# Strassen block products in the last FFN of the first block, and a later split of retention values

**Trace summary.** How to read it: one execution, slowest core, us unless ns; L and a number is a source line. 1 busy time by engine, 2 the same in 40 slices (tenths; PEclk the granted TensorE clock), 3 DMA queues, 4 the chain that set the end, 5 groups by cost and what they waited for, 6 DMA issues and landing times.

```text
span 1978.2 us, 35134 instructions
## 1 busy us (share of the span) xinstructions
PE 1964.9 (99%) x14528; PEld 1854.4 (94%) x14528; DVE 1359.9 (69%) x1420; ACT 1058.8 (54%) x1124; POOL 53.8 (3%) x49
## 2 busy tenths in 40 slices
PE   9999999999999999999999999999999999999998
PEld 8999989999999999899999988999998988999997
DVE  7556665755675576776556674578887675578987
ACT  6544755544454447654444675546555674645553
POOL 2000000100010000010000000000000000000000
PEclk9999999999999999999999999999999999999999
DMA  8554544455555554335554553564554544554553
GB/s 311 192 191 176 185 171 149 171 188 187 190 200 191 191 174 167 128 134 217 190 185 176 181 191 137 207 232 150 216 200 156 198 157 167 204 209 174 202 191 106
DMA packets 52905, 363.14 MB, mean 184 GB/s; under 512 B 5960, under 2 KB 7120, under 8 KB 9808
## 3 DMA queue, kind: packets, MB, share of 16 engines
q1 hardware_dynamic: 51200, 352.99, 49.6%
q0 software_dynamic: 1616, 8.86, 1.2%
HBM read 360.76 MB, written 1.06 MB: 183 GB/s over the span
## 4 chain that ended last, share of the span: by engine, by line
PE 96%; DVE 2%; ACT 1%; issue 1%; DMA 0%; SPq 0%; DVEq 0%
PE ps L316 21%; PE ps L317 21%; PE ps L318 21%; PE ps L359 4%; PE ps L361 4%; PE ps L360 4%; PE ps L739 1%; PE ps L738 1%; PE ps L737 1%; PE ps L622 1%; PE ps L620 1%; PE ps L621 1%; PE ps L1207 1%; PE ps L607 1%; PE ps L601 1%; PE ps L600 1%
## 5 line engine op out<-in xcount | busy, mean ns | idle before, releaser
L267 DVE TENSOR_TENSOR wlo<-raw,whi 128x2048 fp32r<-128x2048 f32 x301 | 694.4, 2310 | 312.4 <-ACT whi L262 311.5
L316 PE MATMUL ps<-in_hi,whi 128*128 128x256 f32 x3104 | 872.0, 281 | 1.2 <-DVE in_lo L1009 1.2
L317 PE MATMUL ps<-in_lo,whi 128*128 128x256 f32 x3104 | 867.0, 279 | 0.0
L318 PE MATMUL ps<-in_hi,wlo 128*128 128x256 f32 x3104 | 866.7, 279 | 0.0
L262 ACT ACTIVATE whi<-raw 128x2048 fp32r<-128x2048 f32 x304 | 580.1, 1912 | 171.9 <-PE ps L318 118.4
L316 PEld LDWEIGHTS ps<-in_hi,whi 128*128 128x128 f32 x3104 | 583.4, 188 | 5.3 <-DVE wlo L296 1.4
L317 PEld LDWEIGHTS ps<-in_lo,whi 128*128 128x128 f32 x3104 | 583.4, 188 | 2.7 <-issue 0.2
L318 PEld LDWEIGHTS ps<-in_hi,wlo 128*128 128x128 f32 x3104 | 583.6, 188 | 0.0
L316 PE MATMUL ps<-h_hi,whi 128*128 128x256 f32 x524 | 145.0, 277 | 0.1
L317 PE MATMUL ps<-h_lo,whi 128*128 128x256 f32 x524 | 144.8, 276 | 0.0
L318 PE MATMUL ps<-h_hi,wlo 128*128 128x256 f32 x524 | 144.8, 276 | 0.0
(11 more groups left out here) (409 smaller groups left out, 2499.9 us busy)
## 6 DMA issues: line engine op xcount, KB each, us to landing
raw<-in_slots SPq DMA_DIRECT2D x330, 1024.0 KB, 4.8
ws<-in_lngb POOLq DMA_DIRECT2D x4, 1024.0 KB, 5.2
raw<-in_slots SPq DMA_DIRECT2D x12, 256.0 KB, 6.5
ws<-in_mem_t POOLq DMA_DIRECT2D x2, 1024.0 KB, 9.1
consts<-in_consts SPq DMA_DIRECT2D x1, 1536.0 KB, 9.2
consts<-in_consts POOLq DMA_DIRECT2D x1, 1472.0 KB, 6.5
x<-in_x_t SPq DMA_DIRECT2D x4, 256.0 KB, 5.5
ws<-m_rows POOLq DMA_DIRECT2D x2, 512.0 KB, 4.0
```

Source lines behind the costliest of these rows:

```text
L267: dve.tensor_tensor(wlo[:, j], raw[:, j], whi[:, j].bitcast(F32), ALU.subtract).then_inc(lo_ready, 1)
L316: pe.matmul(out, whi[:, j, o:o + n], hi, start=start, stop=False, skip_group_check=True)
L317: pe.matmul(out, whi[:, j, o:o + n], lo, start=False, stop=False, skip_group_check=True)
L318: return pe.matmul(out, wlo[:, j, o:o + n], hi, start=False, stop=stop, skip_group_check=True)
```

**Old kernel.**

| what | value |
|---|---|
| median of three runs | 1982.37 us |
| the profiled execution | 1980.01 us |
| its span, first to last instruction | 1978.2 us |
| TensorE busy | 1964.9 us, 99% |
| VectorE busy | 1359.9 us, 69% |
| ScalarE busy | 1058.8 us, 54% |
| mean granted TensorE clock | 0.999 |
| FFN 3, first matmul to the last down product | 875.1 to 1063.6 us |
| FFN 4 | 1336.6 to 1517.4 us |

**Task.**

```python
x = x + 0.5 * swiglu(rmsnorm(x, ffn2_norm[i]), ffn2_w_gate[i], ffn2_w_up[i], ffn2_w_down[i])

def rmsnorm(x, g):
    y = xf * lax.rsqrt(jnp.mean(xf * xf, axis=-1, keepdims=True) + EPS)
    return y * g
def swiglu(h, w_gate, w_up, w_down):
    return (jax.nn.silu(h @ w_gate) * (h @ w_up)) @ w_down
```

**Change tried.** FFN 3 is now computed by `pe_ffn_sw`, `act_ffn_sw` and `dve_ffn_sw` too, as their number q = 0 (the two of the second block become 1 and 2, and counters move by one FFN); `pe_ffn_tok` is gone. What differs for q = 0:

- The first pair is still packed as one slot of gate and one of up, is multiplied by the unnormalised x, and takes `stat` as before.
- VectorE writes `x_scaled` = x times gain times `stat` (eight instructions of 128x256); ScalarE copies it to `scaled_hi` and VectorE writes `scaled_lo`. Half rounds 2 to 19 multiply these instead of `in_hi`, `in_lo`, so they need no `stat` any more. Half rounds 0 and 1 still use `in_hi`, `in_lo`; their results are copied out of PSUM and scaled on either side of the silu (`normed_half`).
- The copy of the turned x over x waits until `x_scaled` is written.
- Before half round 1 TensorE waits until the first pair's product is written (it frees PSUM bank 6); before the loop it waits for `scaled_lo`.
- The residual is added in `join` (0.5 of the new) and `dve_entry`.

In both layers of the second block ScalarE splits slot 10 before the exponential that waits for VectorE's running sums, and VectorE writes the low part of the second half of the retention values after the two masked scores instead of ahead of them.

```diff
+        scaled_hi = nc.alloc_sbuf_tensor_at("scaled_hi", [P, DT, T], F32R, offset=ws_at + 12288 * 4)
+        scaled_lo = nc.alloc_sbuf_tensor_at("scaled_lo", [P, DT, T], F32R, offset=ws_at + 14336 * 4)
...
-        HALVES, HALF0 = 2 * LASTF, 4 * FPAIRS
+        HALVES, HALF0 = 2 * LASTF, 3 * FPAIRS
...
+                normed = q == 0 and not (isinstance(n, int) and n < 2)
+                x_hi, x_lo = (scaled_hi, scaled_lo) if normed else (in_hi, in_lo)
...
             half(2, 0, 0)
+            if q == 0:
+                pe.wait_ge(fin_log, 4)
                 for t in range(2):
+                    for k in range(DT):
+                        last = pe.transpose(ps[:, 2 * t + k // 4, (k % 4) * P:(k % 4 + 1) * P], x[:, k, t * P:(t + 1) * P], ident)
+                last.then_inc(x_turned, 1)
+                pe.wait_ge(ffn_mul, HALF0 + 1)
...
             half(3, 0, 1)
+            if q == 0:
+                pe.wait_ge(x_tok_set, 1)
             down_a(0, 4, 0, True)
             down_b(0, True)
+            if q == 0:
+                pe.wait_ge(fin_lo, DT * 4 + 1)
...
+                three_hi(4, 0)
+                sums_high(0)
+                copy_out(0, 3)
+                x_tok_copy(act)
+                p_high(0, None, side0)
+                q_high(0, side0)
+                silu_normed(0)
+                act.activation(scaled_hi[:, :, :], x_scaled, ACT.Copy).then_inc(fin_hi, 1)
+                act_hi(act, c + 5, r3)
+                copy_out(1, 4)
+                silu_normed(1)
...
+            def normed_half(n, out):
+
+                dve.wait_ge(ffn_hh, HALF0 + n + 1)
+                dve.tensor_tensor(silu_sw[:, 0:T], silu_sw[:, 0:T], stat[:, :], ALU.mult).then_inc(ffn_gate, 1)
+                dve.wait_ge(ffn_silu, HALF0 + n + 2)
+                dve.tensor_tensor(silu_sw[:, 0:T], silu_sw[:, 0:T], stat[:, :], ALU.mult).then_inc(ffn_scaled, 1)
+                dve.wait_ge(ffn_scaled, HALF0 + n + 2)
+                mul(n, out)
...
+                for k in range(DT):
+                    last = dve.scalar_tensor_tensor(x_scaled[:, k], x[:, k], par("ffn2_norm1", k), stat[:, :], ALU.mult, ALU.mult)
+                last.then_inc(sw_joined, 1)
...
+                    dve.scalar_tensor_tensor(v, new, 0.5, v, ALU.mult, ALU.add).then_inc(sw_joined, 1)
...
+            hi(S_RV2 + 1)
             act.wait_ge(ml_dve, LD("nm", l))
             act.activation(rows[0:4, ROW_E], rows[0:4, ROW_B], ACT.Exp).then_inc(ml_act, 1)
-            hi(S_RV2 + 1)
...
-            value_lo(1, r_v, vr_hi, vr_lo)
...
                 dve.tensor_tensor(scores2[:, w], ps[:, w, 0:384], decay[:, w], ALU.mult).then_inc(ret_dve, 1)
+            value_lo(1, r_v, vr_hi, vr_lo)
```

More of the change, by code:

```diff
@@ L623, in pe_down_part @@
             return last
[L625 to L694, removed]
@@ L710, in build @@
         THREE = slice(0, 1536)
+        x_scaled = view(8192, DT, T)
+        HIDDEN_HI = tuple(HALF0 + n for n in (2, 6, 10))
         BANK_M1, BANK_M5, BANK_M6, BANK_M7 = 5, 6, 7, 3
@@ L833, in act_ffn_sw, with copy_out @@
[L833 to L843, removed]
+            def copy_out(n, slots):
+                act.wait_ge(slot_used, c3 + slots)
+                act.wait_ge(ffn_mul, HALF0 + n + 1)
+                act.activation(silu_sw, half_ps(n), ACT.Copy).then_inc(ffn_hh, 1)
@@ new lines, in silu_normed @@
+            def silu_normed(n):
+                act.wait_ge(ffn_gate, HALF0 + n + 2)
+                act.activation(silu_sw[:, 0:T], silu_sw[:, 0:T], ACT.Silu).then_inc(ffn_silu, 1)
+            if q == 0:
+                act_hi(act, c + 2, r3)
+            act_hi(act, c + 3, r3)
+            if q == 0:
+                act_log_exp(act)
+                act.wait_ge(fin_sums, 4)
+                act.activation(stat[:, :], ps[:, 3, 0:T], ACT.Ln, scale=1.0 / D, bias=eps[:, 0:1]).then_inc(fin_log, 1)
+                act.wait_ge(fin_log, 4)
+                act.activation(stat[:, :], stat[:, :], ACT.Exp, scale=-0.5).then_inc(fin_factor, 1)
+                act.wait_ge(ffn_gate, HALF0 + 1)
+                act.activation(silu_sw, hidden_sw, ACT.Silu).then_inc(ffn_silu, 1)
+                three_hi(4, 0)
[9 more added lines that the diff above has]
+                silu_normed(1)
+            else:
+                act.wait_ge(slot_used, c3 + 2)
+                act.activation(pair(silu_sw), ps[:, 6:8, 0:256], ACT.Silu).then_inc(ffn_silu, 1)
+                three_hi(4, 0)
+                sums_high(0)
+                evict(0, 3)
+                act.wait_ge(h_turned, q)
+                for m in range(2):
+                    last = act.activation(side_m(side0, m), thirds(ps[:, 3, m * T:(m + 1) * T]), ACT.Copy)
+                last.then_inc(ffn_hh, 1)
+                p_high(0, None, side0)
+                q_high(0, side0)
+                act_hi(act, c + 5, r3)
+                evict(1, 4)
@@ L3112, in _ @@
                 act_ffn_in(act, f"ffn2_norm{n}", x_tile(2 * n + 1))
-                act_ffn(act, 2 * n + 1, f2, 0, True, act_x_tok if n else None)
+                if n == 0:
+                    act_ffn(act, 2 * n + 1, f2, 0, True)
+                else:
+                    act_ffn_sw(act, 0, f2, 0, act_x_tok)
             act.activation(one_r[:, :], ones[:, 0:2], ACT.Copy)
@@ L3202, in _pad, with _ffn @@
     return out
-def _ffn(gate, up, down, by_tokens=False):
+def _ffn(gate, up, down, by_tokens=False, by_features_first=False):
     g, u, d = _pairs(gate), _pairs(up), _accs(down)
@@ L3212, in _ffn @@
         d = [np.concatenate([v[:, 0:512], v[:, 1536:2048], v[:, 1024:1536], v[:, 512:1024]], axis=1) for v in d]
-        out = _wides(np.concatenate([gate[:, :256], up[:, :256]], axis=1)) + [a[1], b[1], d[0]]
+        out = [g[0], u[0]] if by_features_first else _wides(np.concatenate([gate[:, :256], up[:, :256]], axis=1))
+        out += [a[1], b[1], d[0]]
         for i in range(1, FPAIRS - 2):
```

213 lines of the change are left out of this document (131 added, 82 removed).

**Outcome.** The kernel needs nearly the same time, 0.38% more.

The changed kernel takes 1990.36 us (median of 6 runs, 1988.3 to 1992.33), the kernel before 1982.38 beside it (6 runs): ratio 1.0038, 95% interval [1.0027, 1.0049], 8.0 us slower. The forecast was 1986.6 in 1981.5 to 1990.5.

A forecast was written before the change was run, and what follows sets the result against it. TensorE, busy 99% of the span, was taken as the bound. Saved matmuls -6.3, waits +10.2, clock ramp +1.5 and retention -1.2 gave +4.2 on 1982.37, so 1986.6 us, range 1981.5 to 1990.5.

The forecast's parts named there:

- Three waits: FFN 3, before half round 1, down_a and down_b: TensorE waits 0.8, 3.0 and 6.4 us, together 10.2.
- the bound of 1.2: First layer's retention: the 1.22 us wait for the scores' low part goes, -1.2 us; bounds 0 to -1.2.
- The second: Wait before down_a: TensorE ready at 901.2, VectorE's low part of p done at 904.2, 3.0 us.
- the one step that was short: VectorE's x_scaled ahead of down_a: eight instructions of 0.33, taken as 2.7 us, range 2.7 to 3.8.
- The third: Wait before down_b for the silu of half round 1, ready at 912.7: 6.4 us.
- So I count one ramp: After the 6.4 us wait, eight 512-column matmuls at 0.427 instead of 0.2325: 1.5 us, bounds nothing to 3.0.
- the second rival: TensorE's clock: ramp paid twice or twice as long, +5.7 to +7, about 1988.7 us; chance 0.12.
- the fall from the end of the kernel: Clock after the trace's last matmul: fell 3.9 us after the work, read as later than 3.0, earlier than 6.4.
- The loop is that of rows 2: FFN 3's loop: VectorE in time, rounds carry themselves as in FFN 4, TensorE busy 155.00 of 155.00 us.
- -6.3: FFN 3's block products: nine pairs need 21 matmuls instead of 24, 27 x 0.2325 = 6.3 us of TensorE work gone.
- the first wait of 0.77: Before half round 1: TensorE comes at 894.72, bank 6 free at 895.4, a wait of 0.8 us forecast.

The follow-up runs named there:

- the warm run: Changed kernel plus unused 128x512 matmuls, 12 ahead of the first down_a's wait and 24 ahead of the first down_b's: 1989.36 us, ratio to before 1.0033.
- the version with everything together: Changed kernel with scaled_hi/scaled_lo 32 bytes on, half round 1's copy early, down_b waiting only for it, ScalarE's silu and VectorE's short steps earlier: 1981.34 us, ratio 0.9989.
- the shift alone: Changed kernel with only scaled_hi and scaled_lo moved 32 bytes further on in the work space: 1987.8 us, ratio to before 1.0028.
- the run with two GpSimd steps: The version with everything together, low parts of the first weight sums and of the first down slot's three blocks moved from VectorE to GpSimd: 1985.39 us, ratio 1.0011.
- the GpSimd runs: The version with everything together, VectorE low parts moved to GpSimd: weight sums 1983.04 us; also the down slot's blocks 1985.39; weight sums behind x_scaled 1982.48.

**Why the prediction was right or wrong.**

**The direction and the place were right.** Three waits, at the matmuls named, the last the longest and ended by the silu; none comes back in the loop; retention gives 1.45, a little beyond the bound of 1.2.

**The waits were right, step by step.** From start to start they are 0.77, 3.55 and 4.84, where 0.8, 3.0 and 6.4 were said. The second is longer by the one step that was short: `x_scaled` took 3.2 instead of 2.7 (inside the range given). The third is shorter because `down_a` ran at the lower level and took 3.7 us instead of 2.1: 4.84 + 1.62 = 6.5. In all 10.8 for 10.2.

**The clock was mis-sized.** "So I count one ramp", 1.5 us. Both waits brought the clock down, which is the second rival's mechanism; its first ramp was free, since `down_a` is followed by a wait. The price is `down_b`, all 12 of whose matmuls ran low: 5.23 us for 2.80, so 2.4, which the warm run gave back (2.32). The step that failed read the fall from the end of the kernel, 3.9 us after the work, as a bound for a wait of 3.0; the wait was 3.39 by its bracket, and the clock fell as `down_a` began. The Trainium skill, "TensorE: Matmul & The Clock Gate", section "HAM oscillation — how this bites in real kernels", has every data wait of its kernel send the engine back; by that rule both waits bring the clock down, and the windows from 906 to 910 and from 914 to 916 agree. After the shorter waits of the version with everything together (0.86, 1.22 and 1.95 us) the clock stayed at 1.00.

**A term was missing.** "The loop is that of rows 2" took the scaled x for as fast a stream as `in_hi`. 864 matmuls at 0.1196 on average instead of 0.1168 are 2.4 us; the shift alone gave back 2.5 in the loop. Before's trace had rows that could have warned: retention streams `vr_hi`, which lies at the very offset (12288) that `scaled_hi` got, and its products stood 0.12 apart:

```profile
1122.00 0.28 PE L2289 MATMUL ps<-vr_lo,pr_hi 128*128 128x256 f32 x1
1122.12 0.28 PE L2292 MATMUL ps<-vr_hi,pr_lo 128*128 128x256 f32 x1
1122.24 0.28 PE L2288 MATMUL ps<-vr_hi,pr_hi 128*128 128x256 f32 x1
```

The sum on the measure: -6.3 + 3.55 + 4.84 + 1.6 + 2.4 + 2.5 = +8.6; measured 175.32 - 166.60 = 8.72. With the first wait of 0.77 and retention's -1.45 that makes +7.9 of the 8.0.

**That the time lies in the range is partly luck.** It stands 3.8 us above the forecast and 0.1 under the range's upper end. Of the 3.8, 0.6 are the waits, 0.9 the clock, 2.5 the pitch, and retention takes 0.25 off. The upper end leaves room for the second rival's two ramps, of which only one cost anything; the pitch, the largest part, stood in no term and in no rival.

**What to carry to other kernels.**

Saving matmuls pays only if the new scheme's first round has its operands in time; here the mended start still cost about what the 27 matmuls saved. So write out the other engines' rows up to that round, and look for waits that ask for more than they need (a bank's copy, not the silu behind it). Price a longer wait on TensorE (here 3.4 us and more; waits under 2 us left the clock up) with the lower clock of what follows, unless another wait follows that. A tile that is moved to another place is not the same operand: compare the pitch of matmuls that read that place already.

**What the runs showed of the hardware that was not expected.**

**The place of a streamed tile changes the pitch of its matmuls.** For 128x256 at the full clock it lay between 0.1133 and 0.1200. 32 bytes were worth 2.5 us in the loop of one FFN. The one run with `in_hi` and `in_lo` moved by 32 bytes and `h_hi` and `h_lo` by 64 took 11.9 us longer; its profile has 9.2 more in matmuls on the first two, 7.3 on the others, and some 1.9 less elsewhere. The place is not all: with `h_hi` where it was, ten down slots in a row of one FFN (from 381.7 to 533.4 in the version with everything together) ran at 0.1178, and before (from 380.8 to 530.7) at 0.1134. Most slots stand at one of these two paces, and neighbours mostly at the same; what chooses is not shown. So a single number for `h_hi` at a place, as the later expectations use it, does not hold, and the rule stays open. Sliding operands, stationary or streamed, one at a time would tell more; that was not tried.

**GpSimd stops VectorE.** One VectorE instruction at a time stood for about as long as GpSimd's (4.82 beside 4.60, 4.66 beside 4.86). In the run with two GpSimd steps (894.72 to 903.23) the two products at 895.19, which read one tile from PSUM, kept their 0.75. The Trainium skill, "SBUF — State Buffer", section "🔬 SBUF: two separate sides", calls the port pair that the two share an exclusive lock held for a whole instruction, and counts VectorE instructions with two SBUF inputs among those that need it against a GpSimd step that reads SBUF; these rows agree. One does not fit at sight: L901, with two such inputs, kept 0.28 at 904.17 though GpSimd's row begins at 904.01; when GpSimd's step really began to read is not in the trace.

The trace of before could have told this ahead of the GpSimd runs, at the start of FFN 3:

```profile
879.85 1.24 POOL L439 TENSOR_TENSOR ws<-x 128x512 f32<-128x512 f32 x1
880.12 0.41 DVE L1165 SCALAR_TENSOR_TENSOR x<-ps,x 128x256 f32<-128x256 f32 x1
880.45 0.92 DVE L1009 SCALAR_TENSOR_TENSOR in_lo<-x,params,in_hi 128x256 fp32r<-128x256 f32 x1
...
883.79 1.35 POOL L442 TENSOR_TENSOR ws<-ws 128x512 f32<-128x512 f32 x1
884.10 3.20 DVE L267 TENSOR_TENSOR wlo<-raw,whi 128x2048 fp32r<-128x2048 f32 x1
```

Beside GpSimd the step with one tile in PSUM kept its 0.41, that of L1009 took 0.92 where it takes 0.47 alone, and the split 3.20 where it takes 2.29.
